# Order of small steps between large matmuls in a two-block transformer kernel

**Profiler page.** How to read it: one execution, slowest core, us unless ns; L and a number is a source line. 1 busy time by engine, 2 the same in 40 slices (tenths; PEclk the granted TensorE clock), 3 DMA queues, 4 the chain that set the end, 5 groups by cost and what they waited for, 6 DMA issues and landing times.

```text
span 2702.2 us, 32566 instructions
## 1 busy us (share of the span) xinstructions
PE 2651.4 (98%) x13511; PEld 2138.8 (79%) x13511; DVE 1412.1 (52%) x2195; ACT 1013.8 (38%) x1484; POOL 113.6 (4%) x87
## 2 busy tenths in 40 slices
PE   9999999999999998999999998999999999999998
PEld 4778888987887877888887776888888776888887
DVE  6877577644444456543455655443443564543343
ACT  2343133533333344432343564331233465422233
POOL 0000000000000000000000100010100010010010
PEclk9999999999999999999999999999999999999999
DMA  9355555222222211222222121222223211223222
GB/s 402 127 203 217 213 200 200 94 87 75 75 79 79 79 63 63 109 99 94 92 107 112 54 76 47 96 103 91 106 94 115 78 60 47 94 104 107 80 103 75
DMA packets 46883, 297.02 MB, mean 110 GB/s; under 512 B 5136, under 2 KB 7312, under 8 KB 17552
## 3 DMA queue, kind: packets, MB, share of 16 engines
q1 hardware_dynamic: 46592, 294.42, 29.0%
q10 hardware_dynamic: 144, 0.52, 0.1%
HBM read 292.82 MB, written 2.10 MB: 109 GB/s over the span
## 4 chain that ended last, share of the span: by engine, by line
PE 89%; DVE 7%; ACT 2%; issue 1%; DMA 0%; SPq 0%; DVEq 0%
PE PS L556 88%; PE PS L614 1%; DVE AA L1513 1%; DVE WL L1513 1%; ACT AA L1061 1%; DVE SPO L1513 1%; ACT WH L1061 1%; DVE SPL L1513 1%; DVE AR L1536 1%; DVE SPL L1516 1%; DMA XT<-xt 0%; ACT TMP L1061 0%; DVE XT L1513 0%; DVE Ya L1516 0%; DVE K L1513 0%
## 5 line engine op out<-in xcount | busy, mean ns | idle before, releaser
L556 PE MATMUL PS<-H1H,WH 128*128 128x512 f32 (+1 forms) x2144 | 830.2, 387 | 18.3 <-DVE WL L1513 7.3
L556 PE MATMUL PS<-H1H,WL 128*128 128x512 f32 (+1 forms) x2144 | 814.7, 380 | 0.0
L556 PE MATMUL PS<-H1L,WH 128*128 128x512 f32 (+1 forms) x2144 | 814.3, 380 | 0.0
L1513 DVE TENSOR_TENSOR WL<-RAW,WH 128x1024 fp32r<-128x1024 f32 (+1 forms) x400 | 525.6, 1315 | 485.8 <-ACT WH L1061 484.5
L1061 ACT ACTIVATE WH<-RAW 128x1024 fp32r<-128x1024 f32 (+1 forms) x400 | 439.9, 1101 | 285.2 <-PE PS L556 281.0
L556 PEld LDWEIGHTS PS<-H1H,WH 128*128 128x128 f32 x2144 | 403.4, 188 | 105.0 <-issue 16.1
L556 PEld LDWEIGHTS PS<-H1L,WH 128*128 128x128 f32 x2144 | 403.5, 188 | 78.5 <-issue 5.0
L556 PEld LDWEIGHTS PS<-H1H,WL 128*128 128x128 f32 x2144 | 403.2, 188 | 77.2
L556 PE MATMUL PS<-H2Hb,WH 128*128 128x512 f32 (+1 forms) x408 | 160.8, 394 | 0.8 <-DVE WL L1513 0.8
L556 PE MATMUL PS<-H2Hb,WL 128*128 128x512 f32 (+1 forms) x408 | 154.4, 378 | 0.0
L556 PE MATMUL PS<-H2Lb,WH 128*128 128x512 f32 (+1 forms) x408 | 153.8, 377 | 0.0
(11 more groups left out here) (269 smaller groups left out, 3312.2 us busy)
## 6 DMA issues: line engine op xcount, KB each, us to landing
RAW<-stream SPq DMA_DIRECT2D x169, 1024.0 KB, 4.8
AR<-stream SPq DMA_DIRECT2D x56, 1024.0 KB, 7.1
RAW<-stream SPq DMA_DIRECT2D x64, 704.0 KB, 4.0
RT<-ret SPq DMA_DIRECT2D x2, 1536.0 KB, 6.0
MIX<-stream SPq DMA_DIRECT2D x4, 640.0 KB, 18.2
XT<-xt SPq DMA_DIRECT2D x4, 512.0 KB, 9.4
y<-XT SPq DMA_DIRECT2D x16, 128.0 KB, 1.8
MIX<-stream SPq DMA_DIRECT2D x1, 1024.0 KB, 18.3
```

Of the source, the lines that this page charges most:

```text
L556: return nc.tensor.matmul(out, weights, moving, start=start, stop=stop, skip_group_check=True)
L1513: return nc.vector.tensor_tensor(out, a, b, op)
```

**Old kernel.**

| what | before |
|---|---|
| median time | 2698.11 us |
| profiled execution, its own time | 2704.04 us |
| profiled execution, span | 2702.2 us |
| TensorE matmul busy | 2651.4 us (98%) |
| TensorE weight load busy | 2138.8 us (79%) |
| DVE busy | 1412.1 us (52%) |
| ScalarE busy | 1013.8 us (38%) |
| GpSimd busy | 113.6 us (4%) |
| share of TensorE in the chain that ended last | 89% |

**Task.**

```python
for l in range(DEPTH):
    h = rms_norm(x, norm1_g[l])
    rq, rk, rv, rg, sq, sk, sv = jnp.split(h @ w_in[l], IN_SPLITS, axis=-1)
    ret = chunk_retention(apply_rotary(rq), apply_rotary(rk), rv)       # 4 heads of 128
    ret = head_group_norm(ret, ret_norm_g[l]) * jax.nn.silu(rg)
    sb = head_rms_norm(stick_breaking(sq, sk, sv), sb_norm_g[l])        # 4 heads of 128
    x = x + jnp.concatenate([ret, sb], axis=-1) @ w_out[l]
    h = rms_norm(x, norm2_g[l])
    x = x + (jax.nn.silu(h @ w_gate[l]) * (h @ w_up[l])) @ w_down[l]

# stick_breaking, for one block of queries; z = q k^T / sqrt(d)
log_keep = jnp.where(valid, jax.nn.log_sigmoid(-z), 0.0)
later = lax.cumsum(log_keep, axis=3, reverse=True) - log_keep
w = jnp.where(valid, jnp.exp(jax.nn.log_sigmoid(z) + later), 0.0)
out = w @ v
```

**Modification.** In the second block, `s1` works through the key blocks from the smallest (128 columns) to the largest (512), in two halves, and ScalarE and DVE turn the rotary key between the halves; every key block signals separately. `s2` accumulates from the smallest block on and starts after two channel blocks of the gate tile, not four. The sum of squares of the retention head moves from ahead of the query tile (phase 3) to the middle of the key tile (phase 2), ahead of the scores. `s3` writes bank 5 and not 2, both sums of squares bank 7, and the output product's first tiles use banks 0, 1, 6. `group` keeps two channel blocks for the tile by tile part in the three output products, not one. At the end of the first block's attention, the scores of the last head pair come earlier and the steps lie at other places.

```diff
         for t in range(out, out + 3):
-            take(t, (0, 1, 3))
+            take(t, (0, 1, 6))
         for t in range(out + 3, ffn):
-            take(t, (2, 4, 5, 6, 7))
+            take(t, (2, 3, 4, 5, 7))
...
-SBK = ((2, 0), (3, 0), (4, 0), (3, 384))
-LBK = ((5, 0), (6, 0), (7, 0), (6, 384))
-
-VBK = ((2, 3, 4, 5), (0, 1, 6, 7))
+SBK = ((2, 0), (3, 0), (4, 0), (4, 256))
+LBK = ((5, 0), (6, 0), (7, 0), (7, 256))
+
+VBK = ((3, 4, 5, 2), (0, 1, 6, 7))
...
+                elif t == 71:
+                    scores(7, 1)
...
     turn_v(7, 2)
-    scores(7, 1)
+    scores(7, 2)
 
     def tail(n):
 
-        if n == 9:
-            values(7, 0)
-        elif n in (7, 15, 20):
-            turn_p(7, {7: 1, 15: 2, 20: 3}[n])
-            if n == 20:
-                values(7, 1)
-        elif n in (8, 16):
-            scores(7, {8: 2, 16: 3}[n])
+        if n in (1, 8, 13):
+            turn_p(7, {1: 1, 8: 2, 13: 3}[n])
+        elif n == 2:
+            scores(7, 3)
+        elif n in (5, 16):
+            values(7, n // 16)
...
-    group(WO0, [(c.H1H, c.H1L, ho)] * 3, [(c.res, RES[WO0] + n + 1) for n in range(3)], split=7, hook=tail)
+    group(WO0, [(c.H1H, c.H1L, ho)] * 3, [(c.res, RES[WO0] + n + 1) for n in range(3)], split=6, hook=tail)
...
     def s1(l, x):
         h, n = 4 * l + x, 2 * x % 3
         q.wait_ge(c.sqk, 2 * h + 2)
-        products(l, x, c.K[n], c.Q[n], c.zs)
-        for y in (0, 1, 2, 3):
-            free[SBK[y][0]] = (c.zf, 4 * h + y + 1)
+        products(c.K[n], c.Q[n], (3, 2, 1, 0), c.zs)
+        for y in (3, 2, 1, 0):
+            free[SBK[y][0]] = (c.zf, 4 * h + 4 - y)
...
-            for j in range(y, 4):
-                q.wait_ge(c.spo, 4 * h + j + 1)
+            for j in range(3, y - 1, -1):
+                q.wait_ge(c.spo, 4 * h + 4 - j)
...
     def s3(l, x):
         h = 4 * l + x
-        vacate(2)
+        vacate(5)
...
-            elif x and ph == 3:
-                finish(l, x - 1, 1)
 
             def mid(k):
-                if k != 4:
-                    return
-                if x and ph == 0:
+                if x and ph == 0 and k == 4:
                     s3(l, x - 1)
-                elif x and ph == 1:
+                elif x and ph == 1 and k == 4:
                     finish(l, x - 1, 0)
-                elif ph == 2:
+                elif ph == 2 and k == 4:
+                    if x:
+                        finish(l, x - 1, 1)
                     s1(l, x)
-                elif ph == 4:
+                elif ph == 4 and k == 2:
                     s2(l, x)
...
         group(out, [(c.HH, c.HL, mixed)] * 3, [(c.res, RES[out] + n + 1) for n in range(3)],
-              (4, 0, 5, 1, 6, 2, 7, 3), 7, hook)
+              (4, 0, 5, 1, 6, 2, 7, 3), 6, hook)
```

On ScalarE (DVE has the same order with its own steps):

```diff
             elif ph == 2:
                 if x:
                     r2(h - 1)
-                s1_ahead(h)
-            elif ph == 3 and x:
-                finish(h - 1, 1)
+                    finish(h - 1, 1)
+                s1(h, (3, 2))
+                if x:
+                    head_high(h - 1, 1)
+                turned_pair(t, h, 2)
+                s1(h, (1, 0))
+            elif ph == 3:
+                turned_pair(t, h, 3)
```

More of the change, by code:

```diff
@@ L893, in pe_program, with products @@
     ffn(1, FFN1, None, (3, BANK["norm3"]))
-    def products(l, x, K, Q, done):
-        for y in range(4):
+    def products(K, Q, order, done):
+        for y in order:
             b, c0 = SBK[y]
             vacate(b)
-            ins = mm(PS[b][:, c0:c0 + WID[y]], K[:, 128 * y:128 * y + 128], Q[:, 128 * y:512], c0 == 0, True)
-        ins.then_inc(done, 1)
+            mm(PS[b][:, c0:c0 + WID[y]], K[:, 128 * y:128 * y + 128], Q[:, 128 * y:512],
+               y < 2 or y == (3 if order[0] else 2), True).then_inc(done, 1)
     def r1(l, x):
@@ L906, in r1 @@
         q.wait_ge(c.rq, 2 * h + 2)
-        products(l, x, c.K[n], c.Q[n], c.zr)
+        products(c.K[n], c.Q[n], (0, 1, 2, 3), c.zr)
         for y in (0, 1, 2, 3):
@@ L935, in s2 @@
             vacate(b)
-            for j in range(y, 4):
-                q.wait_ge(c.spo, 4 * h + j + 1)
+            for j in range(3, y - 1, -1):
+                q.wait_ge(c.spo, 4 * h + 4 - j)
                 out, key = PS[b][:, c0 + 128 * (j - y):c0 + WID[y]], c.UNEGR if j == y else c.NONESR
-                mm(out, key, c.SPH[:, OFF[j]:OFF[j] + WID[j]], j == y and y != 1, j == 3)
-                ins = mm(out, key, c.SPO[:, OFF[j]:OFF[j] + WID[j]], False, j == 3)
+                mm(out, key, c.SPH[:, OFF[j]:OFF[j] + WID[j]], j == 3 and y != 2, j == y)
+                ins = mm(out, key, c.SPO[:, OFF[j]:OFF[j] + WID[j]], False, j == y)
             ins.then_inc(c.lat, 1)
@@ L951, in s3 @@
             o = 512 * x + 128 * y
-            ins = mm(PS[2][:, 128 * y:512], c.W[0][:, o:o + 128], c.AA[:, OFF[y]:OFF[y] + WID[y]], y == 3, y == 0)
+            ins = mm(PS[5][:, 128 * y:512], c.W[0][:, o:o + 128], c.AA[:, OFF[y]:OFF[y] + WID[y]], y == 3, y == 0)
         ins.then_inc(c.so, 1)
-        free[2] = (c.oo_s, h + 1)
+        free[5] = (c.oo_s, h + 1)
     def finish(l, x, r):
         n = 8 * l + 2 * x + r
-        b = 6 if r else 7
         q.wait_ge(c.rsq if r else c.ssq, 4 * l + x + 1)
-        vacate(b)
-        mm(PS[b][:, :], c.ONES, c.OC[r][:, :], True, True).then_inc(c.fmm, 1)
-        free[b] = (c.fln, n + 1)
+        vacate(7)
+        mm(PS[7][:, :], c.ONES, c.OC[r][:, :], True, True).then_inc(c.fmm, 1)
+        free[7] = (c.fln, n + 1)
     def factor(l):
@@ L1325, in act_program @@
                 scale=0.125 if what == "q" else 1.0).then_inc(c.qk, 1)
-        if t >= 69:
+        if t in (69, 70):
             out_high(2 * (t - 69))
             out_high(2 * (t - 69) + 1)
+    prep(WO0 + 2)
     p_copy(7, 0)
+    exps(7, 1)
     v_copy(7, 1)
     v_copy(7, 2)
-    out_high(6)
-    prep(WO0 + 2)
-    exps(7, 1)
     p_copy(7, 1)
+    for k in (4, 5, 6):
+        out_high(k)
     exps(7, 2)
@@ L1352, in act_program, with s1, s1_high @@
     ffn(1, FFN1, 4, gains=c.AB[:, 0:8])
-    def s1_ahead(h):
-        q.wait_ge(c.zs, h + 1)
+    def s1(h, some):
         q.wait_ge(c.ro, h)
[L1358 to L1361, removed]
+        for y in some:
+            (b, c0), n = SBK[y], 4 * h + 4 - y
             a = c.AA[:, OFF[y]:OFF[y] + WID[y]]
-            q.wait_ge(c.abs, 4 * h + y + 1)
+            q.wait_ge(c.zs, max(n, 4 * h + 2))
+            act(a, PS[b][:, c0:c0 + WID[y]], ACT.Abs).then_inc(c.abs, 1)
+        for y in some:
+            n, a = 4 * h + 4 - y, c.AA[:, OFF[y]:OFF[y] + WID[y]]
+            q.wait_ge(c.abs, n)
             act(a, a, ACT.Exp, scale=-1.0).then_inc(c.sexp, 1)
-            q.wait_ge(c.sexp, 4 * h + y + 1)
+            q.wait_ge(c.sexp, n)
             act(a, a, ACT.Ln, bias=c.ONE).then_inc(c.lnp, 1)
-    def s1(h):
+    def s1_high(h):
         q.wait_ge(c.lat, 4 * h)
-        for y in range(4):
-            q.wait_ge(c.msk, 4 * h + y + 1)
+        for y in (3, 2, 1, 0):
+            q.wait_ge(c.msk, 4 * h + 4 - y)
             act(c.SPH[:, OFF[y]:OFF[y] + WID[y]], c.SPL[:, OFF[y]:OFF[y] + WID[y]]).then_inc(c.sph, 1)
@@ L1382, in s3 @@
         q.wait_ge(c.fl, 2 * h - 1)
-        act(c.OB[0][:, :], PS[2][:, :]).then_inc(c.oo_s, 1)
+        act(c.OB[0][:, :], PS[5][:, :]).then_inc(c.oo_s, 1)
         q.wait_ge(c.oo_s, h + 1)
@@ L1402, in finish, with head_high @@
         n = 2 * h + r
-        OB, OC = c.OB[r], c.OC[r]
+        OC = c.OC[r]
         q.wait_ge(c.fmm, n + 1)
-        act(OC[:, :], PS[6 if r else 7][:, :], ACT.Ln, bias=c.EPSC, scale=1.0 / 128).then_inc(c.fln, 1)
+        act(OC[:, :], PS[7][:, :], ACT.Ln, bias=c.EPSC, scale=1.0 / 128).then_inc(c.fln, 1)
         q.wait_ge(c.fln, n + 1)
         act(OC[:, :], OC[:, :], ACT.Exp, scale=-0.5).then_inc(c.frs, 1)
-        q.wait_ge(c.fg if r else c.fy, h + 1 if r else n + 1)
-        act(chunk(c.HH, h % 4 if r else 4 + h % 4), OB[:, :]).then_inc(c.fh, 1)
+    def head_high(h, r):
+        q.wait_ge(c.fg if r else c.fy, h + 1 if r else 2 * h + 1)
+        act(chunk(c.HH, h % 4 if r else 4 + h % 4), c.OB[r][:, :]).then_inc(c.fh, 1)
     def values_out(l, first):
@@ L1443, in act_program, with turned_pair @@
                 values_out(l, first)
+        def turned_pair(t, h, ph):
+            tp, b = c.TMP["k" if ph == 2 else "q"], BANK[first + 8 + t]
+            q.wait_ge(c.mm, mm_at(first + 8 + t))
+            q.wait_ge(c.rq, 2 * h - 3 + ph)
+            act(tp[0:64, :], PS[b][64:128, :]).then_inc(c.tmp1, 1)
+            act(tp[64:128, :], PS[b][0:64, :]).then_inc(c.tmp2, 1)
         for t in range(20):
@@ L1449, in act_program @@
             elif ph == 3:
-                s1(h)
+                s1_high(h)
             prep(first + 8 + t + 2)
@@ L1455, in act_program @@
                 finish(h - 1, 0)
+                head_high(h - 1, 0)
             elif ph == 2:
@@ L1474, in act_program @@
         finish(h, 0)
+        head_high(h, 0)
         r2(h)
         finish(h, 1)
```

(51 more changed lines are left out.)

**Predicted.** TensorE, busy 98% of the span, was taken as the bound, so only waits and low-clock stretches could be won. Waits 16.2, clock 5 and attention's end 3 made 24 us, less 2: 2676 us, range 2664 to 2690.

**Effect.** Change in run time: -1.5%.

The changed kernel takes 2659.36 us (median of four runs, 2659.30 to 2660.48) against 2698.18 us before: 38.8 us less, a ratio of 0.9854 with a 95% interval of 0.9837 to 0.9872. The profiled execution took 2659.36 us with a span of 2657.6 us. It is faster, and by more than the forecast range allowed.

A forecast was written before the change was run, and what follows sets the result against it.

The forecast's parts named there:

- The wait for the turned key: Second block, tile reusing the turned keys' bank: its 3.1 us wait a layer goes with the key between the halves.
- the cumulative sums start two channel blocks earlier, so the wait for the last attention weights falls from 2.37 to 1.3 us: Second block, stage's end: sums starting 1.4 us earlier cut TensorE's wait for the last weights from 2.37 to 1.3 us.
- The clock: Second block's layer ends: low clock behind waits costs about 4 us a layer; two chances in three, 5 us expected.
- The strongest counter-case: Second block: longer ScalarE and DVE chain makes cumulative sums wait some 3 us in eight heads; 2705 us, slower 0.04.
- Attention's end: End of first block's attention: earlier scores remove one 1.9 us wait, earlier values part of another; 3 us gained.
- The pauses for banks 2 and 3: Second block, stage's end: waits of 0.78 and 1.82 us a layer go, as outputs move to other banks.
- The wait for WL: Second block: 1.1 us wait for the next weights' low part goes; six shared channel blocks end the first output tile earlier.
- The 2 us taken off for ScalarE's longer list: Second block, phase 2: ScalarE's order grows, masked sums come about 1 us later; 2 us subtracted from the gain.
- The five waits of a layer: Second block: waits of TensorE expected to go or shrink, summed as 8.1 us a layer, 16.2 for two layers.

**Why the prediction missed.**

The sign was right; the gain, forecast as 22 us, was 38.8 us, and the range ended at 2664. In what follows `s1` are the scores of a stick-breaking head with the log terms made from them, `s3` is the product of its attention weights and values, and `finish` the sum of squares of a head and the root made of it. Point by point.

**The wait for the turned key was taken at its visible 3.1 us a layer, 6.2 us in all. This step failed: it was the largest part and mis-sized.** The tile that reuses the key's bank did wait 3.1 us a layer, and after the change it waits no more. But the place of the key alone, between two halves of s1, put into the kernel before, took away 15.5 us, and putting the key back behind s1 in the changed kernel cost 19.7. This is the main cause of the outcome. A head of the second block took 42.2 us in the kernel before, 40.7 with this one part and 40.8 in the changed kernel. With that part the list of TensorE's waits shrank by 10.2 us in the stages that it touches: K 6.2 to 0, the splits of the log terms 1.6 to 0, the last attention weights 4.7 to 3.3, and 1.0 ahead of the first output tiles, because the smallest score block had moved from bank 3 to 4. Four s3 records, 3.09 to 3.14 us before, took 2.42 to 2.44: 2.8 us. Together that is 13.0 us of the 15.5; the remaining 2.5 are not assigned. The two traces differ by 20.8 us, since the profiled execution of the kernel before took 5.9 us more than its median; in the trace with this part the clock stayed at full at the first layer's end, where it fell before.

**Waits inside records were not in the sum at all.** s3 waits between its matmuls for the next block of attention weights. Its record shows no idle time ahead of it, only 3.09 us where 2.32 is its length without waiting. Two heads in each of two layers make 3.2 us.

**The step "the cumulative sums start two channel blocks earlier, so the wait for the last attention weights falls from 2.37 to 1.3 us" had the wrong mechanism.** The wait fell to 0.46 us. With the sums again after four channel blocks it was 0.7 us, and the kernel took 2657.9 us, not more but 1.4 us less. DVE takes the first of the sums only at 1617.7 us, 1.9 us after TensorE has ended them, because two low parts of weights and a query stand before it. What moved this wait was DVE's and ScalarE's list ahead of it. With the retention head's finish back in phase 3 it was 1.9 us, and with the key's place alone added to the kernel before 1.7 us.

**Why the key's place reaches that far is shown in part.** With the key last, its product is followed at once by GpSimd's sum on the key, and then DVE's four low parts of log terms take 2.79 us instead of 1.69, and in the changed kernel with the key last a low part of weights takes 2.30 us instead of 1.22. DVE's list ahead of the last weights is longer by that. The Trainium skill, "SBUF — State Buffer", section "Who interferes with whom", says that a DVE instruction with two SBUF inputs contends with a GpSimd instruction that reads SBUF, and that the second to issue blocks. The traces agree in direction: the stretched records are of two SBUF inputs, and each overlaps a GpSimd record. That they are stretched where they overlap was seen in the traces of four kernels (two with the overlap, two without), and it was not tried by itself; with the key between the halves other DVE steps are stretched, by 1.0 us in all instead of 2.1. Of the 19.7 us no part is put down to it alone.

**The clock was right in kind; its size in a median execution is open.** The forecast put 4 us a layer at two chances in three, 5 us in all. In the pair of traces the changed kernel gains 8.3 us a layer behind the last heads (from 17.6 to 25.9 us early), of which the pauses for banks are 2.6. The rest, 5.7 us, is s3 (4.25 to 2.43 us), Q,K, a product of queries and keys (4.22 to 2.32), and eight tile matmuls of 0.56 to 0.63 us; the forecast counted twelve. The granted clocks of that stretch, from 1640 to 1655 us, add up to 10.2 us at the low clock, so by an estimate from them it costs at most 5.1 us, and the remainder is waiting inside s3. That is some 10 us for both layers in this execution. But its mean granted clock was 0.994, and that of executions of 2698 us 0.996; 0.002 of 2700 us is 5.4 us, nearly the whole 5.9 by which it was longer. So by this estimate some 5 us are left in the median, near the forecast; no execution of that length was traced. The strongest counter-case, longer chains on ScalarE making the sums wait 3 us in every head, did not appear: a head took 40.8 us instead of 42.2.

**Attention's end was put at 3 us and is worth 8.9**, by the run with that part put back. This is the second mis-sized term. The forecast took 3 of two waits, 3.8 us in all. It left out those for WL, the low part of the next weights (2.1 us, of which none is left), and the low clock behind the 1.9 us waits, where 48 small matmuls took 3.37 us and now take 2.02.

**The pauses for banks 2 and 3 were right in kind**: 0.78 and 1.82 us a layer, both gone. Put back alone in the changed kernel they cost 3.9 us for both layers, not 5.2, since the pause for bank 3 was 1.3 us and not 1.8; the likely reason is that this bank now holds only one block of scores. The wait for WL, 1.1 us a layer, is gone as forecast; its cause, six shared channel blocks instead of seven, was not run by itself in the second block.

**The 2 us taken off for ScalarE's longer list did not come.** The time from the first scores taken up to the last weights masked fell in the fourth head from 22.6 us (1617.6 to 1640.2) to 19.0 (1602.4 to 1621.3).

**A slip in the sum.** The five waits of a layer, 3.1, 1.1, 1.07, 0.78 and 1.82 us, add up to 7.9 us and not 8.1, 0.5 us too much for both layers. It decides nothing.

What each part is worth, by runs: the key's place 15.5 us (in the kernel before) or 19.7 (in the changed one), attention's end 8.9, the earlier finish 7.2 (with bank 6 for it in phase 3, where the sums still wait 2.0 us for that bank), the banks 3.9, the order of key blocks by size 1.5 at most, the earlier sums -1.4. With the first figure these sum to 35.6 of 38.8 us. The remaining 3.2 are near two waits that are gone too and were not run by themselves, 2.2 us for WL and 0.9 us at the second block's start. That the parts add so well is partly luck, as the two figures for the key show.

**What to carry to other kernels.**

When a tile waits for a bank, look at everything that stands ahead of the freeing instruction on its engine, and put that instruction between halves of the long work; the gain can be more than twice the visible wait (15.5 us where 6.2 were seen), as what is behind it moves too. A list of waits is a lower bound: compare the length of equal records, since waits hide in merged ones, and look at the clock behind each pause. Before dividing up a gain between two traces, compare each traced execution with the median of its kernel; here one was 5.9 us longer. Before moving a step earlier on TensorE, check that its reader takes it up then; here it lay ready for 1.9 us.

**What the runs showed of the hardware.**

No single length of pause decides whether TensorE's clock falls. A wait of 1.9 us ahead of the last s3 left it at full in the run with finish back in phase 3. With the key last in the changed kernel, waits of 1.9 us for the key stood in three heads of a layer, and in the first layer two of the three were followed by a clock of 0.79 and 0.72 in the windows behind them. Pauses of 1.7, 0.8 and 1.3 us stood at both layers' ends of one execution, with Q,K at 2.39 us at the first and 4.08 at the second.

How often it falls differs between executions of one kernel, and the time goes with it. The kernel before took 2696.5 us at a mean granted clock of 0.997, 2698.1 at 0.996, 2701.1 at 0.995 and 2705.0 at 0.994; the changed kernel, with hardly a pause left there, stayed within 1.2 us at 0.998 or 0.999. The Trainium skill, "TensorE: Matmul & The Clock Gate", section "What's actually happening", says that the throttled state is the default and that activity releases it; the runs agree in that only stretches with pauses were slow.

DVE and GpSimd records are longer where they overlap: 1.69 to 2.79 us and 1.29 to 1.67 us for the same instructions, and 1.22 to 2.30 us for a low part of weights. That the one slows the other was not tried by itself.
